# Small step-size projection: output by channel and turned, or straight by token

## What was changed

The 8 columns of dt are projected by token: `T_hi` and `T_lo` become the stationary operand, 128 tokens at a time, and the 8 columns of weights the moving one. The result lies by token in PSUM at once, in bank 7; the eviction by ScalarE and the four transposes are gone, and VectorE reads bank 7. The projection stands behind the first channel block, not ahead of it.

```diff
-            dt_T = Z[0:8, 0, Z_XBC:Z_XBC + 512]
-            dt_taken = s["relu_used"]
...
                     def steps_of_dt():
                         e.wait_ge(s["lo_ready"], 1)
-                        for k in range(KD):
-                            for m, (w, x) in enumerate(((dt_hi, T_hi), (dt_lo, T_hi), (dt_hi, T_lo))):
-                                ins = e.matmul(PS[0:8, 7, :], w[:, k, :], x[:, k, :], start=k == 0 and m == 0, stop=k == KD - 1 and m == 2)
-                        ins.then_inc(s["side_ready"], 1)
-
-                    def turn_dt():
-                        e.wait_ge(dt_taken, 1)
                         for t in range(NT):
-                            ins = e.transpose(PS[:, 6, t * 8:(t + 1) * 8], dt_T[:, t * P:(t + 1) * P], ident[0:8, 0:8])
+                            for k in range(KD):
+                                for m, (x, w) in enumerate(((T_hi, dt_hi), (T_hi, dt_lo), (T_lo, dt_hi))):
+                                    ins = e.matmul(PS[:, 7, t * 8:(t + 1) * 8], x[:, k, t * P:(t + 1) * P], w[:, k, :], start=k == 0 and m == 0, stop=k == KD - 1 and m == 2)
                         ins.then_inc(s["side_ready"], 1)
...
+                    channels(0, 0)
                     steps_of_dt()
-                    channels(0, 0)
-                    turn_dt()
                     channels(0, 1)
                     channels(1, 0)
                     cumulated()
...
-                    e.wait_ge(s["side_ready"], 1)
-                    e.activation(dt_T, PS[0:8, 7, :], ACT.Copy).then_inc(dt_taken, 1)
                     evict(0)
...
-                    e.wait_ge(s["side_ready"], 2)
-                    e.tensor_tensor(dtx, PS[:, 6, 0:32].rearrange("p (t c) -> p t c", t=NT), dtb.unsqueeze(1).to_broadcast([P, NT, 8]), ALU.add).then_inc(s["stage_a"], 1)
+                    e.wait_ge(s["side_ready"], 1)
+                    e.tensor_tensor(dtx, PS[:, 7, 0:32].rearrange("p (t c) -> p t c", t=NT), dtb.unsqueeze(1).to_broadcast([P, NT, 8]), ALU.add).then_inc(s["stage_a"], 1)
```

## What the kernel has to compute

```python
def bidir_ssd(z, xs, bm, cm, dt_f, dt_b, conv_w, conv_b, dtb_f, dtb_b, alog_f, alog_b, d_skip, g_norm):
...
    xbc = jax.nn.silu(depthwise_conv_centred(jnp.concatenate([xs, bm, cm], axis=-1), conv_w, conv_b))
...
    delta_f = jax.nn.softplus(dt_f.astype(f32) + dtb_f.astype(f32))
    delta_b = jax.nn.softplus(dt_b.astype(f32) + dtb_b.astype(f32))
    y_f = ssd_chunked(xh, delta_f, -jnp.exp(alog_f.astype(f32)), bg, cg)
    y_b = jnp.flip(ssd_chunked(jnp.flip(xh, 1), jnp.flip(delta_b, 1), -jnp.exp(alog_b.astype(f32)),
                               jnp.flip(bg, 1), jnp.flip(cg, 1)), 1)
```

## The kernel as it stood

| | |
|---|---|
| Time, median of 3 (lowest to highest) | 3994.22 us (3993.8 to 3999.61) |
| The profiled execution's own time | 3999.61 us |
| Its span | 3997.8 us |
| PE (matmul) busy | 3588.6 us, 90% |
| PEld (weight load) busy | 2382.7 us, 60% |
| DVE (VectorE) busy | 1693.8 us, 42% |
| ACT (ScalarE) busy | 1081.6 us, 27% |

### Profiler output for the unedited kernel

The page is one execution under the profiler, slowest core; times in us unless marked ns, Lnnn a source line. Parts: engine busy times, 40 slices in busy tenths (PEclk is TensorE's granted clock), DMA queues, the critical chain, the costliest instruction groups (busy, mean ns, idle before and its releaser), DMA issues. The chain is left out here.

```text
span 3997.8 us, 44842 instructions
## 1 busy us (share of the span) xinstructions
PE 3588.6 (90%) x17464; PEld 2382.7 (60%) x17464; DVE 1693.8 (42%) x2970; ACT 1081.6 (27%) x1675; POOL 38.6 (1%) x42
## 2 busy tenths in 40 slices
PE   7999978999979899969999859989999779898998
PEld 5766664444458666754444527656766566666666
DVE  6456532112247456431122332368543233576433
ACT  4243320001133343210011223332332043333321
POOL 1000000000001000000000000000000000000000
PEclk9999998999989999989999979999999989899999
DMA  3311148999722411259999441111212321111222
GB/s 128 128 66 53 66 155 349 423 424 423 327 82 74 134 55 53 93 206 423 423 424 423 176 190 53 53 43 53 80 64 105 149 95 53 42 64 49 78 72 97
DMA packets 117625, 644.71 MB, mean 161 GB/s; under 512 B 18564, under 2 KB 28804, under 8 KB 48312
## 3 DMA queue, kind: packets, MB, share of 16 engines
q1 hardware_dynamic: 117432, 642.10, 40.8%
HBM read 631.54 MB, written 14.70 MB: 162 GB/s over the span
## 5 line engine op out<-in xcount | busy, mean ns | idle before, releaser
L1578 PE MATMUL ps<-normed_T_hi,ring_split 128*128 128x512 f32 (+1 forms) x1952 | 640.7, 410 | 39.6 <-PEq L257 13.7
L1578 PEld LDWEIGHTS ps<-normed_T_hi,ring_split 128*128 128x128 f32 (+1 forms) x1952 | 371.5, 194 | 153.7 <-issue 43.9
L1578 PE MATMUL ps<-normed_T_lo,ring_split 128*128 128x512 f32 (+1 forms) x976 | 389.5, 399 | 0.0
L2222 PE MATMUL ps<-normed_T_hi,ring_split 128*128 128x512 f32 x1024 | 338.2, 412 | 9.5 <-DVE branches L2484 7.6
L1854 DVE TENSOR_TENSOR ring_split<-weight_ring,ring_split 128x2048 fp32r<-128x2048 f32 x76 | 174.0, 2289 | 301.9 <-ACT ring_split L1739 301.8
L2222 PEld LDWEIGHTS ps<-normed_T_hi,ring_split 128*128 128x128 f32 x1024 | 194.3, 193 | 83.6 <-issue 32.7
L1578 PEld LDWEIGHTS ps<-normed_T_lo,ring_split 128*128 128x128 f32 (+1 forms) x976 | 188.0, 193 | 42.9
L2222 PE MATMUL ps<-normed_T_lo,ring_split 128*128 128x512 f32 x512 | 203.7, 398 | 0.0
L1634 PE MATMUL ps<-branches 128*128 128x512 f32 x384 | 173.0, 593 | 1.6 <-DVE work L1928 1.6
L1151 PE MATMUL ps<-weight_ring,projected 128*64 128x512 f32 x768 | 167.9, 593 | 0.0
L1739 ACT ACTIVATE ring_split<-weight_ring 128x2048 fp32r<-128x2048 f32 x76 | 144.7, 1907 | 35.7 <-DMA weight_ring<-in_w_slabs 28.1
(11 more groups left out here) (422 smaller groups left out, 6227.4 us busy)
## 6 DMA issues: line engine op xcount, KB each, us to landing
weight_ring<-in_w_slabs SPq DMA_DIRECT2D x78, 1024.0 KB, 4.8
weight_ring<-in_w_exp_gate SPq DMA_DIRECT2D x48, 1024.0 KB, 16.5
weight_ring<-in_w_exp_down SPq DMA_DIRECT2D x48, 1024.0 KB, 12.6
weight_ring<-in_w_exp_up SPq DMA_DIRECT2D x48, 1024.0 KB, 20.3
weight_ring<-in_w_branch_gate SPq DMA_DIRECT2D x32, 1024.0 KB, 4.9
spare_weights<-in_w_exp_up SPq DMA_DIRECT2D x32, 1024.0 KB, 21.5
spare_weights<-in_w_exp_gate SPq DMA_DIRECT2D x32, 1024.0 KB, 20.7
spare_weights<-in_w_exp_down SPq DMA_DIRECT2D x32, 1024.0 KB, 16.1
```

The lines of the kernel that those rows point to most:

```text
L1578: ins = e.matmul(dst, lhs(k, m), rhs(k, m), start=k == 0 and m == 0, stop=k == KD - 1 and m == 2)
L2222: ins = e.matmul(dst, lhs(k, m), rhs(k, m), start=k == 0 and m == 0, stop=k == KD - 1 and m == 2)
```

## Expected

TensorE's own queue was taken to set the time: 11.5 us added less 6.3 us removed is 5.2 us per layer, 10.4 us for two, so 3994.2 + 10.4 = 4004.6 us, range 3998 to 4013.

## Timing with the edit

The kernel now needs 0.61% more time.

| | before | after |
|---|---|---|
| Time, median | 3997.79 us | 4021.69 us |
| Profiled execution's span | 3997.8 us | 4016.8 us |
| PE busy | 3588.6 us | 3608.9 us |
| PEld busy | 2382.7 us | 2411.1 us |

The ratio is 1.0061, with a 95% interval of 1.0047 to 1.0077: the change costs some 24 us. One of the runs after took 4806.53 us at a mean granted clock of 0.73; it is left out of the ratio as disturbed.

What follows compares the result with a forecast made beforehand.

Steps and rivals of the forecast that it cites:

- That PE's queue sets the time in the front stage: Front stage: PE runs almost without idle time, its only wait on vector work 0.4 us, so its changes count once per layer.
- What was removed, 6.3 us a layer: Old projection: 24 wide matmuls 5.4 us, four transposes 0.4 us, PE's wait for dt_lo 0.5 us, all gone per layer.
- the earlier start: Stage's start: PE no longer waits for dt_lo before its first matmul, estimated at 0.5 us per layer.
- the slow start: Stage's start: 1.5 us at the lower clock isn't removed; the first channel block now runs there and pays it.
- The 96 small matmuls at 0.12 us each, 11.5 us: New projection: the 128x128 weight load sets the pace of the 8-column matmuls, adding 11.5 us per layer.
- Nothing added to the blocks that follow: Two channel blocks behind: other engines' steps start later but keep their place relative to them, so nothing is added or hidden.
- The fall of the clock: During the 96 small matmuls: if the granted clock fell, several us more would come on top of the forecast.
- The rival (loads at 0.08 us each, no loss): Small matmuls: loads at the 8x128 pace, 7.7 us for 96, net 1.4 us per layer, 3997; chance of no change 0.25.

## Review

### Why the prediction was wrong: the price of the small matmuls was taken at a clock that they didn't keep

The forecast was 4004.6 us, slower by 10 us, with an upper bound of 4013. The measured time was 4021.69 us against 3997.79 us, slower by 24 us (ratio 1.0061, 1.0047 to 1.0077). The direction was right; the size was not. The step that failed is the price of 96 matmuls of 8 columns, taken at 0.12 us each for the whole row of them.

**The main cause.** The 96 matmuls of 8 columns make TensorE's granted clock fall from 2.4 to 1.2 GHz while they run. In the first layer the first 40 started 0.11 us apart at a granted clock of 1.00. The other 56 started 0.21 us apart at 0.50. The clock stayed there for the first 5 us of the channel block behind them. With the same 96 weight loads in the same place, but 256 columns moved through each instead of 8, the clock stayed at 1.00, the 96 took 11.34 us instead of 16.36 us, and the kernel took 4002.29 us (ratio 1.0017, 1.0007 to 1.0027). So the fall comes from how little moves through between the loads, and not from the loads. With the old form of the projection in the new place the clock stayed up as well (3996.52 us, ratio 1.0003), so the place isn't the cause. PE was busy for 100% of the time with 8 columns and with 256: the busy share does not show the fall.

**That PE's queue sets the time in the front stage, so that each microsecond counts once in each layer: right there.** PE's only wait on vector work in the front stage was 0.4 us before and after. The front stages became 13.6 and 12.4 us longer, nearly all of which can be found in PE's own instructions. PE never waited for the vector work behind dt, as forecast. That all of it reaches the end of the kernel did not hold for this pair of profiles: of 26 us, 19 did.

**What was removed, 6.3 us a layer: right within 1.3 us.** The old projection and its transposes gave back 5.9 us and the earlier start 0.5 us. Not seen: the slow start at the head of the stage took 8.31 us for 24 matmuls in both layers, where it had taken 6.97 us in the first and 8.22 us in the second.

**The 96 small matmuls at 0.12 us each, 11.5 us: the step that failed.** It was taken from eight matmuls of the kernel before that ran within one microsecond at a granted clock of 1.00, at 0.124 us each. As the price of a 128x128 weight load at full clock the figure is good: 0.111 us was measured with 8 columns and 0.118 us with 256. But eight in a row don't show what the clock does in 96. Measured were 16.36 us in the first layer and 16.35 us in the second, 4.9 us over the term.

**Nothing added to the blocks that follow: the same failure.** The block behind the small matmuls took 7.95 us (54.94 to 62.89) instead of 5.62 us (44.05 to 49.67), as the low clock outlasts its cause. The two together are 4.9 + 2.3 = 7.2 us a layer, 14.4 us in all, about what lies between 10 and 24 us. That they come so close is in part luck: the slow start added 1.4 us more, and some us came back outside the front stages.

**The fall of the clock was named, but not priced.** The forecast had it in one sentence, "several us more", and left the upper bound at 4013. The trace of before had a price for loads at the lower clock. Just ahead of the second layer's front stage stand 32 transposes that load 128x128 each. In the first part of them, at a granted clock of 0.50, some 18 start in 3.80 us, 0.21 us apart (busy times of these transposes alone: start:end, length, then PE and PEld busy, clock, DMA share, GB/s):

```profile
1174.00:1177.80 3.80, 3.80 (x19) 3.80 (x20) 0.50 0.93 294
```

At 0.21 us each, 96 loads are 20 us in place of 11.5, some 17 us more in two layers. That is an estimate of about 4022 us with the clock low for the whole row, and an upper bound that held this case would have covered the measured time.

**The rival (loads at 0.08 us each, no loss): wrong.** It was taken from transposes whose loads are 8 rows by 128 columns. The small matmuls with loads of 128x128 started 0.111 us apart on average at full clock.

The Trainium skill, "TensorE: Matmul & The Clock Gate", section "LDWEIGHTS (loading the stationary operand)", gives a load's time as its columns divided by 1.2 GHz. For 128 columns that is an estimate of 107 ns; the trace agrees at full clock, with 111 ns between the starts of the small matmuls, and differs at a granted clock of 0.50, where it measured 213 ns. The same page's section "What's actually happening" says that a monitor sets the share of TensorE's clock pulses that pass, half or all of them, by how busy the engine has been. Its table "Why this matters for your kernels" warns of gaps in which PE is idle; by that rule there would have been no fall here, as PE had no gap, but the measured clock was 0.50, and the measurement decides.

**What isn't settled.** The front stages became 26 us longer, the profiled span 19 us, the median 24 us. Two stretches elsewhere make up as much as the 7 us between 26 and 19: in them the same matmuls ran at a mean granted clock that was higher by 0.02 and took 2.2 and 4.9 us less. Why the clock stood lower for less time there isn't known: each kernel has one profile. With only the place of the projection changed, the profiled span was 4.6 us shorter than before with front stages that were longer by 1.9 us, so such differences arise without any small matmuls. With 256 columns the front stages grew by 10.1 us, close to the forecast's 10.4 us, and yet the median by only 6.3 us. It wasn't tried how few of the small matmuls in a row, or how few columns between 8 and 256, would keep the clock.

### What to carry to other kernels

Before turning a matmul round so that the small side moves, count the weight loads: here 24 matmuls of 512 columns (5.4 us) became 96 loads of 128x128, which cost 11.3 us even at full clock, to save four transposes and an eviction that cost 0.4 us on PE. A long run of matmuls that move few columns can pull the granted clock down while PE shows as 100% busy, and the blocks behind it pay as well. So read the granted clock by stretch, not PE's busy share, and give such a run a price at both clocks. If such matmuls must be, 256 columns cost hardly more than 8 did at full clock (0.118 against 0.111 us), and here they kept the clock up; dealing them out among large matmuls didn't help, but slowed those too (4030.67 us). Neither form beat the kernel before, whose projection with 24 wide matmuls was the cheapest of all that were measured.

### What the runs showed of the hardware

- The granted clock fell from 1.00 to 0.50 about 4.3 us into a run of matmuls with 128x128 loads and 8 moving columns, in both layers, without any idle time of PE; it returned about 5 us into the 512-column matmuls that followed in the changed kernel.
- One matmul of 512 columns behind every four of 8 didn't hold it up: the group's time went from 0.6 to 0.7 us to 1.28 us. Matmuls of 256 columns at the same rate of loads, 96 in 11.34 us, did.
- At the low clock the interval of the load-bound matmuls nearly doubled too, from 0.111 to 0.213 us, as that of the 512-column ones did, from 0.23 to 0.43 us.
